# Transposing the normalised input by DMA instead of on TensorE, with the modulation on ScalarE alone

## The edit

From chunk 7 on (`XT = 7`), SyncE issues a DMA transpose of `xsb` straight into the chunk's `hT` buffer, at the head of the step two before the chunk's own. ScalarE then modulates all eight blocks of `hT` in place, with one activation for each. TensorE's eight transposes and VectorE's four operations for these chunks are gone, and the projections wait for ScalarE instead of VectorE.

```diff
+XT = 7
+        def wait_xT(e, c):
+            if c < XT:
+                e.wait_ge(s_["pe_xT"], c + 1)
+            else:
+                e.wait_ge(d_[f"xT{c % 2}"], 16 * ((c - XT) // 2 + 1))
...
 # SyncE
+            def x_transpose(c):
+                e.wait_ge(s_["act_xs"], c + 1)
+                e.wait_ge(s_["pe_u"], c - 2)
+                e.dma_start_transpose(out=hT[c % 3][:], in_=xsb[c % 2][:]).then_inc(d_[f"xT{c % 2}"], 16)
...
             for s in range(N0, G + LO + 1):
+                if XT <= s + 2 < G:
+                    x_transpose(s + 2)
                 if s + 5 < G:
                     front(s + 5)
...
 # TensorE
             def project(ps, c, col0, sem):
-                e.wait_ge(s_["dve_hT"], c + 1)
+                if c < XT:
+                    e.wait_ge(s_["dve_hT"], c + 1)
+                else:
+                    e.wait_ge(s_["act_hT"], c + 1)
...
+                    elif s < XT:
+                        e.wait_ge(s_["dve_hT"], s + 1)
                     else:
-                        e.wait_ge(s_["dve_hT"], s + 1)
+                        e.wait_ge(s_["dve_T"], n_state(g - 1))
                     kv(g)
...
                 qk_(s)
-                if s + 1 < G:
-                    if has_state(g):
-                        e.wait_ge(s_["dve_T"], n_state(g))
-                    else:
-                        e.wait_ge(s_["dve_hT"], s + 1)
+                if s + 1 < XT:
+                    e.wait_ge(s_["dve_T"], n_state(g))
                     x_transpose(s + 1)
...
 # ScalarE
             def xs(c):
                 e.wait_ge(s_["pool_rs"], c + 1)
                 if c >= 2:
-                    e.wait_ge(s_["pe_xT"], c - 1)
+                    wait_xT(e, c - 2)
...
             def hT_half(c):
-                e.wait_ge(s_["pe_xT"], c + 1)
+                wait_xT(e, c)
...
-                for k in range(4):
-                    ins = e.activation(out=hT[c % 3][:, k, :], in_=p4.bitcast(BF16)[:, k * 128:(k + 1) * 128], func=AF.Identity,
-                                       scale=gsT[:, k, b:b + 1], bias=shT[:, k, b:b + 1])
+                for k in range(4 if c < XT else 8):
+                    src = p4.bitcast(BF16)[:, k * 128:(k + 1) * 128] if c < XT else hT[c % 3][:, k, :]
+                    ins = e.activation(out=hT[c % 3][:, k, :], in_=src, func=AF.Identity, scale=gsT[:, k, b:b + 1], bias=shT[:, k, b:b + 1])
...
 # VectorE
-                if s + 1 < G:
+                if s + 1 < XT:
                     hT_half(s + 1)
```

More of the change, by code:

```diff
@@ L38 @@
     "c0 c1 c2 wa0 wa1 wa2 wa3 wq0 wq1 wq2 wq3 wq4 wq5 wq6 wq7 w_gv w_rv w_rg w_gg w_gu w_o wo0 wo1 gate s4 "
-    "qkT yT0 yT1 yT2 x0 x1 x2 xb0 xb1 xb2 o0 o1 o2"
+    "xT0 xT1 qkT yT0 yT1 yT2 x0 x1 x2 xb0 xb1 xb2 o0 o1 o2"
 ).split()
```

## The program it belongs to

```python
def hybrid_layer(x, c, positions, ...):                 # x: 16 x 2048 x 1024 f32
    mod = einsum('bd,de->be', silu(c), w_ada) + b_ada
    shift, scale, gate = split(mod, 3, axis=-1)
    h = rmsnorm(x, g_pre) * (1.0 + scale[:, None, :]) + shift[:, None, :]
    proj = einsum('bsd,de->bse', h, w_in)               # 1024 -> 7 * 512
    gu, gv, gg, rq, rk, rv, rg = split(proj, PROJ_SPLITS, axis=-1)
    y_gmlp = gmlp_branch(gu, gv, gg, ...)               # u * (tril(Ws) LN(v) + b) * silu(gg), per 128 positions
    y_ret = retention_branch(rq, rk, rv, rg, positions, ...)  # rotary, decayed retention, GroupNorm, * silu(rg)
    y = concatenate([y_gmlp, y_ret], axis=-1)
    y = rmsnorm(einsum('bsm,md->bsd', y, w_out), g_post)
    return x + gate[:, None, :] * y
```

## The kernel as it stood

| | |
|---|---|
| time, median of 3 runs | 667.13 us (667.11 to 667.98) |
| profiled execution | 668.79 us; span of its slowest core 667.3 us |
| spans of the 8 cores | 661.2 to 667.3 us |
| TensorE (PE) matmul busy | 592.6 us, 89% of the span |
| VectorE (DVE) busy | 405.1 us, 61% |
| GpSimd (POOL) busy | 374.0 us, 56% |
| ScalarE (ACT) busy | 317.0 us, 48% |
| DMA transposes of q and k | 29, median 3.3 us from issue to landing |
| DMA transposes of y | 29, median 3.2 us |

### Profiler output for the unedited kernel

The page is one execution under the profiler, slowest core; times in us unless marked ns, Lnnn a source line. Parts: engine busy times, 40 slices in busy tenths (PEclk is TensorE's granted clock), DMA queues, the critical chain, the costliest instruction groups (busy, mean ns, idle before and its releaser), DMA issues.

```text
span 667.3 us, 13071 instructions; the slowest of 8 cores (661.2 to 667.3 us)
## 1 busy us (share of the span) xinstructions
PE 592.6 (89%) x3466; PEld 288.4 (43%) x3466; DVE 405.1 (61%) x1234; ACT 317.0 (48%) x730; POOL 374.0 (56%) x502
## 2 busy tenths in 40 slices
PE   0179878999999999899999999999999999999975
PEld 0123434544444444444544444444444444445431
DVE  1036634866777666765686666766676668666544
ACT  2234146654445555555545455545555555544241
POOL 2135162556556666666666556666666667666640
PEclk9999888999999999999999999999999999999997
DMA  8999999452435444444334444344444432233324
GB/s 147 197 322 199 194 189 205 122 97 95 127 82 110 127 128 126 127 115 103 115 112 127 110 114 124 99 127 127 127 127 126 113 111 80 88 91 93 95 80 157
DMA packets 85614, 86.00 MB, mean 129 GB/s; under 512 B 63400, under 2 KB 68904, under 8 KB 85544
## 3 DMA queue, kind: packets, MB, share of 16 engines
q1 hardware_dynamic: 77528, 72.59, 38.9%
q0 software_dynamic: 8016, 12.58, 12.6%
HBM read 65.76 MB, written 16.78 MB: 124 GB/s over the span
## 4 chain that ended last, share of the span: by engine, by line
POOL 35%; PE 21%; DMA 17%; DVE 13%; issue 11%; ACT 2%; POOLq 1%; DVEq 1%; SPq 0%; ACTq 0%
DMA qkT<-qk 12%; POOL xb L325 6%; POOL qk L300 5%; POOL qk L299 5%; DMA stage<-w_ada 5%; DVE tmpz L961 5%; POOL vln L291 5%; POOL lnr L283 4%; POOL gnr L307 4%; PE pr L393 4%; PE p L393 3%; PE pq L393 3%; DVE lnst L866 3%; PE pq L454 3%; PE pq L461 2%
## 5 line engine op out<-in xcount | busy, mean ns | idle before, releaser
L393 PE MATMUL pr<-w_in_sb,hT 128*128 128x512 bf16 x760 | 175.1, 380 | 0.0
L706 ACT ACTIVATE vh<-pr,lnb,lnr 128x128 f32<-128x128 f32 x120 | 45.2, 458 | 190.1 <-POOL lnb L285 190.1
L393 PE MATMUL p<-w_in_sb,hT 128*128 128x512 bf16 x520 | 123.5, 381 | 0.0
L393 PE MATMUL pq<-w_in_sb,hT 128*128 128x512 bf16 x512 | 118.5, 385 | 1.6 <-DVE tmpz L961 1.4
L393 PEld LDWEIGHTS pr<-w_in_sb,hT 128*128 128x128 bf16 x760 | 73.2, 98 | 84.3 <-issue 3.6
L454 PE MATMUL pq<-w_out_sb,yT 128*128 128x512 bf16 x480 | 108.5, 379 | 0.0
L280 POOL TENSOR_TENSOR lnr<-lnmv,eps 128x4 f32<-128x4 f32 x32 | 6.4, 201 | 180.7 <-DVE lnmv L870 180.7
L952 DVE TENSOR_SCALAR zra<-zss 128x1 f32<-128x1 f32 x32 | 6.8, 214 | 134.1 <-ACT junk L740 134.1
L393 PEld LDWEIGHTS pq<-w_in_sb,hT 128*128 128x128 bf16 x512 | 48.8, 99 | 57.4 <-issue 4.8
L454 PEld LDWEIGHTS pq<-w_out_sb,yT 128*128 128x128 bf16 x480 | 46.9, 98 | 56.7
L393 PEld LDWEIGHTS p<-w_in_sb,hT 128*128 128x128 bf16 x520 | 47.7, 98 | 48.4 <-issue 0.8
(11 more groups left out here) (135 smaller groups left out, 855.0 us busy)
## 6 DMA issues: line engine op xcount, KB each, us to landing
xf<-x SPq DMA_DIRECT2D x32, 512.0 KB, 4.2
xb<-x SPq DMA_DIRECT2D x32, 512.0 KB, 3.3
out<-xb SPq DMA_DIRECT2D x32, 512.0 KB, 2.7
w_in_sb<-w_in POOLq DMA_DIRECT2D x10, 512.0 KB, 28.8
stage<-w_ada POOLq DMA_DIRECT2D x8, 512.0 KB, 13.8
stage<-w_ada POOLq DMA_DIRECT2D x2, 1024.0 KB, 53.0
xb<-w_in SPq DMA_DIRECT2D x3, 512.0 KB, 10.9
gp<-w_in SPq DMA_DIRECT2D x2, 512.0 KB, 14.4
```

The source lines that it names most:

```text
L393: ins = e.matmul(ps, lhsT=hT[c % 3][:, k, :], rhs=w_in[:, k, col0:col0 + 512], start=(k == 0), stop=(k == 7))
L706: ins = e.activation(out=vh[:, qs], in_=b_gv(c)[:, qs], func=AF.Identity, scale=lnr[c % 2][:, q:q + 1], bias=lnb[c % 2][:, q:q + 1])
```

## A guess before measuring

It took a ring of waits between landings of the transposed q and k, not TensorE's work, as the bound: 667.1 us, less about 1 us at the beginning, a little back for DMA traffic, gives 666.6 us; range 663.0 to 671.5 us.

## On the chip

New time over old: 0.9978, so close to no change.

The changed kernel takes 666.33 us (median of 18 runs), the kernel before, run beside it, 667.61 us. The ratio is 0.9978, with a 95% interval of 0.9970 to 0.9986: about 1.5 us less, of 667.

A forecast was written before the change was run, and what follows sets the result against it.

The forecast's parts named there:

- The ring as the limit: From the eighth chunk on, a ring of waits, not TensorE's work, bounds the kernel; its qk transposes start 17.57 us apart.
- about 667 us less 1 us: Whole kernel: 667.1 us, less about 1 us at the beginning, a little back for DMA traffic, giving 666.6 us.
- ScalarE has room for four more activations: ScalarE, each changed step: about 1.52 us more work fits in 2.0 us of idle waits, so later work starts unchanged.
- The new DMA transpose is hidden: DMA queue behind qk and y: about 3.3 us, hidden, with most of a step before the next qk transpose.
- The feared 0.2 us in each of 25 steps: Slower side, chance 0.30: qk transpose lands 0.2 us later each step, or ScalarE delays the mask as much; 672 us.
- TensorE will wait about 1.2 us at the scores: TensorE at the scores, each step: arrives about 0.6 us earlier and waits about 1.2 us for the qk transpose.
- the 0.61 us of the eight transposes: TensorE, each of 25 steps: removing eight transposes frees 0.61 us, which is not a link of the ring.
- The first steps keep some of TensorE's saving, 1.2 us: First steps, before the ring has taken over: only these can keep some saving; two would give 1.2 us, an estimate.

## Afterwards

### Why the prediction was right, and where its reasons were not

**Main cause.** Taking eight TensorE transposes (they held TensorE for 0.45 us) and four VectorE operations (1.10 us) out of each of 25 steps moved the time by only 1.5 us, because neither was on the path. The path is a ring: GpSimd's normalisation work and its rotation of q and k, their DMA transpose, the scores, VectorE's mask and statistics, and GpSimd again. A plain step takes 14.05 us from the scores to the end of the rotation, 0.14 us to the issue and about 3.35 us to the next scores, the same before and after. With one 1.27 us operation of GpSimd left out of that ring from chunk 7 on, the kernel before fell from 668.1 to 653.6 us and the changed one to 648.0 us. So the ring set the time. With the ring shorter the two kernels lie 5.6 us apart in place of 1.5 us, so a part of the saving had lain in the ring's shadow: 4 us by these times, 2.5 us by the traces of steps 7 to 31. TensorE's whole saving would be 25 x 0.45 us, 11 us; what still hides the rest there was not settled.

**The ring as the limit, and "about 667 us less 1 us": right.** 666.6 us was forecast and 666.33 us measured. The gain was to be about 0.5 us, and it is 1.5 us (0.9 to 2.0 us). That the forecast came so near is in part luck, because the small terms that it was added up from came about in other ways, as told below.

**ScalarE has room for four more activations: right.** They took 1.66 us more (3.18 against 1.52 us), forecast 1.52 us. They used up ScalarE's wait ahead of the gate's SiLU, but the wait ahead of the GroupNorm scaling fell from 15.9 to 7.9 us over 17 steps and was not used up. With VectorE's angle operations left out, the kernel with all eight blocks on ScalarE took 660.5 us and the one that leaves four on VectorE 661.9 us, with overlapping intervals: no cost of ScalarE's share shows.

**The new DMA transpose is hidden: right.** It is issued after those of qk and y, and the time from the issue of the qk transpose to the next scores did not change in a plain step (3.35 us in step 9, before and after). The feared 0.2 us in each of 25 steps did not come.

**"TensorE will wait about 1.2 us at the scores": too much.** It waited 0.89 us a step for the DMA transpose (15.1 us over 17 steps, on the slowest core), where it had waited 0.59 us. The term that was too large is the 0.61 us of the eight transposes: the next matmul started 0.45 us after the first of them, so TensorE had no more than that to gain.

**"The first steps keep some of TensorE's saving, 1.2 us": right in size by luck, wrong in mechanism.** The steps 5 to 7 did lose 1.23 us, but nearly none of it through TensorE. In step 6, 0.61 us went because two VectorE operations of that step, which build the diagonals of the gate, met other operations of GpSimd; moving just that ahead of VectorE's half of the modulation in the old kernel, with all transposes on TensorE, took step 6 from 20.36 to 19.76 us. In step 5, 0.42 us is a pause of SyncE's queue between the rotation's end and the issue of the transpose (0.56 us in the old kernel and in both kernels made from it, 0.14 us in every kernel with the DMA transposes of x); why it pauses is open. In step 7, 0.17 of 0.21 us are in GpSimd's part, ahead of the transpose. TensorE's saving shows only in the last steps 29 and 30, where GpSimd has less to do and TensorE had come late for the scores: 17.20 us before, 17.02 and 17.01 us after.

**What the prediction did not see: VectorE's work, off the path, times GpSimd's, on it.** With x transposed by DMA and VectorE's half of the modulation kept, the kernel took 663.57 us, ratio 0.9943 (0.9924 to 0.9962), more than twice the gain of the full change (0.9978). Without that half, VectorE starts its operations on the rotary angles, which it computes in every fourth step, earlier, and there it stalls GpSimd: from the scores to the end of the rotation it is 14.54 to 14.90 us in the steps 11, 15, 19, 23 and 27, against 14.15 to 14.25 us with the half kept. With the angle operations left out both kernels run at 14.05 us in these steps, and between the scores of chunks 4 and 31 they take 477.03 and 477.08 us. So the shift of work to ScalarE cost about 2 us, through VectorE's order and not, as far as these runs show, through ScalarE's load.

In the traces the two engines hold each other up: a negation of 128x4 on GpSimd took 1.34 us beside two VectorE operations of 1.28 us together, and 0.20 us otherwise; a 128x256 subtraction of VectorE took 1.45 us beside GpSimd's rotation (1.26 us an operation), and 0.42 us otherwise. The Trainium skill, page "SBUF — State Buffer", section "SBUF: two separate sides", says that VectorE operations with two SBUF inputs (or in a two-port mode) and GpSimd operations (against the two-input kind, those that read SBUF) share one pair of ports as an exclusive lock, and that whoever starts first holds it for the whole instruction. These rows agree: the diagonals (from `identf` and `gT`) and the last angle operation have two SBUF inputs, and the loser's row is longer by 1.14 and 1.03 us, near the winner's 1.28 and 1.26 us. Other rows do not agree: after the change the same subtraction took its 0.42 us from 412.50 us on, while GpSimd's `gnr`, which reads SBUF too, ran from 411.80 us for 1.07 us, and it took 0.42 or 0.43 us on all cores wherever it met that operation. So not every GpSimd instruction holds VectorE up for its whole row.

### What to carry to other kernels

Before taking work off an engine, follow the chain for one period and ask whether that engine is a link of it; 25 x 0.45 us of TensorE was worth 1.5 us at most while the ring stood. Then compare traces step by step, since a small net difference can be the sum of larger ones with both signs. When GpSimd is on the path, place VectorE's operations with two SBUF inputs where VectorE is the one that can wait: an idle VectorE that starts them sooner can make the kernel slower.

### What was not expected of the hardware

About three times in a run the qk transpose lands 0.7 us late. In the kernel before it happens in steps 11, 13 and 17 on all cores, and in the changed kernel in 18, 20 and 23. From the chain, core 4, before:

```profile
310.89 4.06 DMA qkT<-qk
```

and after:

```profile
433.35 4.08 DMA qkT<-qk
```

The DMA view of the last part of both transfers (313.3 to 315.1 us, and 435.6 to 437.6 us) has one packet of another queue in it; columns are packets, MB and share of the engines' time:

```profile
q14 instruction: 1, 0.01, 1.1%
```

```profile
q14 instruction: 1, 0.01, 1.0%
```

On all eight cores each of the 24 such landings before had one instruction packet 1.4 to 1.8 us ahead of the next scores, and the 16 landings of steps 14 and 22, 0.2 to 0.6 us late, had one 1.7 to 2.0 us ahead. In steps 8 to 28 no landing without a packet came later than 3.5 us after its issue, and those with a packet further ahead (2.3 us or more, step 28) were not late either. The late steps stayed at 11, 13 and 17 when only TensorE's and SyncE's programs changed in length (x by DMA, VectorE's half kept) and moved when ScalarE's and VectorE's did; without VectorE's angle operations one late landing was left with all eight blocks on ScalarE and none with four. It looks as if they were set by where those programs cross a block of instructions. That is a coincidence in the traces; no run tested it. Over a run it is a lottery of about 0.7 us a ticket, three tickets before and three after, so it adds little to the 1.5 us; the two smaller delays in steps 14 and 22 (0.5 us together) went with the change.
